# Fetches for the end placed behind the last weights, and scatters spread over the last gate and up products

**Profile.** How to read it: one execution, slowest core, us unless ns; L and a number is a source line. 1 busy time by engine, 2 the same in 40 slices (tenths; PEclk the granted TensorE clock), 3 DMA queues, 4 the chain that set the end, 5 groups by cost and what they waited for, 6 DMA issues and landing times.

```text
span 744.5 us, 11092 instructions
## 1 busy us (share of the span) xinstructions
PE 639.0 (86%) x3962; PEld 357.1 (48%) x3962; DVE 294.2 (40%) x876; ACT 147.7 (20%) x253; POOL 73.1 (10%) x109
## 2 busy tenths in 40 slices
PE   3589998697999999997989999999797689299392
PEld 3357775475974444553534554454333244046141
DVE  2429946234441244353433344344323033123145
ACT  3131113103512212121111122121202011012023
POOL 4000311901010010000100001001000001000000
PEclk9899999699799999999999999999989799699697
DMA  8999653943976999999999999999999999965932
GB/s 274 407 410 398 245 226 124 393 187 146 377 289 234 421 420 419 418 421 409 414 418 420 420 405 416 420 412 422 418 420 418 420 420 421 419 287 212 421 134 64
DMA packets 48107, 260.89 MB, mean 350 GB/s; under 512 B 6629, under 2 KB 10369, under 8 KB 23203
## 3 DMA queue, kind: packets, MB, share of 16 engines
q1 hardware_dynamic: 41750, 248.74, 82.5%
q0 software_dynamic: 5616, 10.42, 3.8%
q10 hardware_dynamic: 685, 1.01, 0.6%
HBM read 262.68 MB, written 4.16 MB: 358 GB/s over the span
## 4 chain that ended last, share of the span: by engine, by line
PE 59%; DMA 26%; SPq 7%; ACT 3%; DVE 2%; issue 2%; POOL 1%; DVEq 0%; ACTq 0%
PE gu_ps L1765 21%; DMA gu_w<-in_w_up 21%; PE y_ps L1797 8%; DMA w_in_sb<-in_w_in 5%; PE y_ps L1570 3%; PE gu_ps L1570 3%; PE bank L1698 3%; PE bank L1570 3%; SPq L530 2%; PE bank L1699 2%; PE gu_ps L1687 2%; PE bank L1512 2%; PE gu_ps L1512 2%; SPq L531 2%; PE y_ps L1512 2%
## 5 line engine op out<-in xcount | busy, mean ns | idle before, releaser
L1765 PE MATMUL gu_ps<-gu_w,xg 128*32 128x512 f32 (+2 forms) x1248 | 215.2, 629 | 41.0 <-DMA gu_w<-in_w_up 40.5
L1765 PEld LDWEIGHTS gu_ps<-gu_w,xg 128*32 128x32 f32 (+2 forms) x1248 | 71.1, 128 | 182.4 <-issue 182.4
L1797 PE MATMUL y_ps<-d_w,hidT 128*32 128x512 f32 (+2 forms) x624 | 105.8, 596 | 0.5 <-ACT hidT L829 0.5
L1202 DVE TENSOR_TENSOR hidg<-silg,gu_ps 128x256 f32<-128x256 f32 x30 | 18.5, 617 | 196.4 <-ACT silg L827 195.3
L1698 PE MATMUL bank<-scat,y_lo 128*128 128x288 f32 x232 | 75.1, 342 | 2.4 <-DVE acc L1363 2.3
L696 POOL DMA_INDIRECT x_rows<-h_rows,slot_i x30 | 32.1, 1070 | 443.6 <-DVE slot_v L1269 439.6
L1363 DVE TENSOR_TENSOR acc<-bank,acc 128x288 f32<-128x288 f32 x120 | 54.5, 457 | 46.6 <-PE bank L1699 42.8
L1699 PE MATMUL bank<-scat,y_hi 128*128 128x288 f32 x232 | 65.5, 297 | 0.0
L1284 DVE SCALAR_TENSOR_TENSOR y_lo<-y_ps,slot_v,y_hi 128x1024 fp32r<-128x1024 f32 x29 | 37.2, 1284 | 52.7 <-ACT y_hi L837 52.7
L837 ACT ACTIVATE y_hi<-y_ps,slot_v 128x1024 fp32r<-128x1024 f32 x29 | 32.3, 1114 | 123.8 <-PE y_ps L1797 123.8
L1797 PEld LDWEIGHTS y_ps<-d_w,hidT 128*32 128x32 f32 (+2 forms) x624 | 31.5, 122 | 50.1 <-issue 49.1
(11 more groups left out here) (368 smaller groups left out, 611.0 us busy)
## 6 DMA issues: line engine op xcount, KB each, us to landing
gu_w<-in_w_gate SPq DMA_DIRECT2D x64, 1024.0 KB, 15.5
gu_w<-in_w_up SPq DMA_DIRECT2D x64, 1024.0 KB, 20.1
d_w<-in_w_down SPq DMA_DIRECT2D x64, 1024.0 KB, 21.8
ada<-in_w_ada SPq DMA_DIRECT2D x6, 4096.0 KB, 20.7
w_in_sb<-in_w_in SPq DMA_DIRECT2D x1, 4608.0 KB, 30.4
w_out_sb<-in_w_out SPq DMA_DIRECT2D x1, 4096.0 KB, 17.7
w_in_sb<-in_w_in SPq DMA_DIRECT2D x1, 3072.0 KB, 37.7
x_keep<-xT SPq DMA_DIRECT2D x1, 1152.0 KB, 6.1
```

The costliest lines, as they stand in the source:

```text
L1765: ins = nc.tensor.matmul(gu_ps[rows_of_part[t], 0, :], tokens_of(step, t, k), gu_w[part.slot][:, :, k, :], start=(k == 0), stop=(k == C - 1))
L1797: ins = nc.tensor.matmul(y_ps[rows_of_part[t], cols], hidT[:, f, rows_of_part[t]], d_w[part.slot][:, f, cols], start=(f == 0), stop=(f == ...
```

**Starting point.**

- median of 3 runs: 748.89 us (747.68 to 750.21)
- profiled execution: 746.27 us, span 744.5 us
- TensorE matmuls busy: 639.0 us, 86% of the span
- VectorE busy: 294.2 us, 40%
- ScalarE busy: 147.7 us, 20%
- mean granted TensorE clock: 0.936
- DMA: 260.89 MB, mean 350 GB/s
- chain of waits: PE 59%, DMA 26%, SyncE's queue 7%

**Reference program.**

```python
x = x + g_m * (jnp.concatenate([ya, yb, yc], axis=-1) @ w_out)
h = rms_norm(x, norm_ffn_g) * (1 + sc_f) + sh_f
x = x + g_f * moe_ffn(h, ...)          # routed experts + shared expert
...
def expert_step(acc, ew):
    wg, wu, wd, g = ew
    hid = jax.nn.silu(x @ wg) * (x @ wu)
    return acc + (g[:, None] * (hid @ wd)).astype(acc.dtype), None
...
return rms_norm(x, final_norm_g), ...
```

**Modification.** SyncE's waits and fetches for gf_sb, xE and g_bc move from ahead of the last step's loads to behind them. TensorE scatters column block k of step 28 ahead of the k-th group of gate and up products of the last step, instead of all eight behind the second group. VectorE waits for xE ahead of its first add, and updates each block of xE right behind the add of that block, instead of all eight behind the last add.

```diff
--- before.py
+++ after.py
@@ -560,13 +560,6 @@
                     if h.load not in started:
                         started.append(h.load)
                         new.append(h.load)
-                if step is STEPS_L[L]:
-                    sp.wait_ge(y_full, early_last + 1)
-                    sp.dma_start(gf_sb[0:N_SEQ_ALL, :], gf_keep).then_inc(gf_in, 16)
-                    sp.dma_start(gf_sb[N_SEQ_ALL:N_SEQ_ALL + 1, :], b_ada[:, 5 * D:6 * D]).then_inc(gf_in, 16)
-                    sp.dma_start(xE[:, :, :], x_keep).then_inc(x_back, 16)
-                    sp.dma_start(g_bc[:, :], final_norm_g.rearrange("(o d) -> o d", o=1).broadcast_to([TT, D])
-                                 ).then_inc(g_bc_in, 16)
                 for load in new:
                     if load.follows_shared:
                         sp.wait_ge(psum_full, J.full("su1"))
@@ -579,6 +572,11 @@
                     elif load.after >= 0:
                         sp.wait_ge(y_full, load.after + 1)
                     load_d(load)
+            sp.wait_ge(y_full, early_last + 1)
+            sp.dma_start(gf_sb[0:N_SEQ_ALL, :], gf_keep).then_inc(gf_in, 16)
+            sp.dma_start(gf_sb[N_SEQ_ALL:N_SEQ_ALL + 1, :], b_ada[:, 5 * D:6 * D]).then_inc(gf_in, 16)
+            sp.dma_start(xE[:, :, :], x_keep).then_inc(x_back, 16)
+            sp.dma_start(g_bc[:, :], final_norm_g.rearrange("(o d) -> o d", o=1).broadcast_to([TT, D])).then_inc(g_bc_in, 16)
             yp, ys = y_prompt[0], y_sample.rearrange("b t d -> (b t) d")
             for a in range(2):
                 sp.wait_ge(y_made, a + 1)
@@ -1435,11 +1433,10 @@
 
             overflow_dve()
             spread(L)
+            dve.wait_ge(x_back, 16)
             for c in range(C):
                 add_event(LAST + c, c)
-            dve.wait_ge(acc_added, ADDS)
-            dve.wait_ge(x_back, 16)
-            for c in range(C):
+                dve.wait_ge(acc_added, LAST + c + 1)
                 nc.vector.scalar_tensor_tensor(xE[:, c, 0:SEQ], acc[:, c, 0:SEQ], mod[:, 5, c, 0:1], xE[:, c, 0:SEQ],
                                                ALU.mult, ALU.add).then_inc(xe_ready, 1)
             chain(nc.vector.tensor_tensor(tmps2[:, :, :, :], sample(acc), mod[:, 5, :, 1:].unsqueeze(3)
@@ -1884,12 +1881,10 @@
             pe.wait_ge(hidT_done, L)
             for part in parts:
                 pe.wait_ge(gu_in[part.slot], 32 * part.load.use + 32)
+            pe.wait_ge(y_lo_done, L)
+            pe.wait_ge(scat_done, L)
             for k in range(C):
-                if k == 2:
-                    pe.wait_ge(y_lo_done, L)
-                    pe.wait_ge(scat_done, L)
-                    for c in range(C):
-                        scatter(LAST + c, (L - 1,), c)
+                scatter(LAST + k, (L - 1,), k)
                 for t, part in enumerate(parts):
                     ins = nc.tensor.matmul(gu_ps[rows_of_part[t], 0, :], tokens_of(parts, t, k), gu_w[part.slot][:, :, k, :],
                                            start=(k == 0), stop=(k == C - 1))
```

**After the run.** Change in run time: -0.24%.

The changed kernel takes 746.99 us (median of 17 runs, 744.62 to 748.87) against 748.70 us before; ratio 0.9976, 95% interval 0.9965 to 0.9987. It is 1.7 us faster, where 10.9 us were forecast. The time lies outside the range of 735.0 to 742.0 us.

The account below looks back on a forecast made before the run. The prediction took TensorE's wait for step 29's late gate and up weights, held behind SyncE's 30.4 us wait, as the bound. Savings of 9.0 + 1.9 = 10.9 us gave 738.0 us, range 735.0 to 742.0.

Parts of the forecast that it names:

- The weights come free early: Step 29's expert weights: SyncE asks at about 655, gate and up land near 685; TensorE no longer waits 9.0 us.
- xE in near 698: End of SyncE's queue: xE lands near 698, behind gate and up weights near 685 and down weights near 695.
- The order that turns lateness into a stop: If weights start no earlier, xE lands near 711, delaying VectorE's first add and the third scatter: about 752 us; slower 0.03.
- Products and scatters in 11.7 us: TensorE, last step: 64 products 7.15 us plus 16 scatter matmuls about 2.1, plus 2.4 for low clock; before, 13.6 us.
- The 4.7 us: TensorE's clock should stay low for some 4.7 us after 696.25, adding 2.4 us to products and scatters.
- The 9.3 us: TensorE, last step: all 64 products (7.15 us) and 16 scatter matmuls (about 2.1) at the higher clock.
- the 1.9 us set down for the spread scatters: TensorE, last step: the saving of 1.9 us beside the 9.0 us wait, products and scatters taking 11.7 us, before 13.6.
- The end behind the products: The tail behind the last product, at 718.89 before the change, stays as it was.

**Why the change gave 1.7 us and not 10.9.**

**The main cause.** The change contains a gain of 8.9 us and a stop that takes most of it back. With only the fetches moved behind the last weights the kernel took 739.83 us against 748.76 before; with all of the change, 746.99. The difference is one wait: VectorE waits for xE (the residual, fetched back from HBM behind the last weights) ahead of its first add of step 28, the last step but one; xE now lands at 708.48, TensorE has two scatter banks, and it stands 5.54 us ahead of the third scatter. Within that stop the granted clock falls to 1.2 GHz once more, from 706.4 to 713.2, and the next two groups of one scatter and eight products take 2.65 and 2.15 us instead of 1.46, another 1.9 us. Together that is 7.4 us. It agrees with the run in which only the queue of the moved fetches differs: with the same orders and xE fetched through ScalarE's queue the kernel took 740.65 us, and counted from the end of step 28 in the profiled executions, 45.7 us to the end instead of 52.8.

**The weights come free early: right.** The forecast read SyncE's wait of 30.4 us, ahead of the fetches that the change moves, as what held the last weights. It went, the DMA's gap of ten microseconds filled, and TensorE no longer waited 9.04 us for weights, in the changed kernel and in the run with the moved fetches alone. The last gate and up weights landed at 693.1, not near 685, which TensorE, asking for them at 698.3, did not notice.

**xE in near 698: wrong, and the step that failed.** The forecast divided the bytes in the queue by the mean rate, and never set the arrival that came out beside the moment at which VectorE asks. VectorE waits for all 16 increments of xE's semaphore, one for each share of the transfer, so it is the last one that counts. The increments in the traces (us) show when they came; gate and up weights of an expert raise one semaphore, so their 32 increments stand together:

```text
transfer                    kernel                        first   middle  last
last gate and up weights    before                        700.9   703.0   705.2
last gate and up weights    changed                       679.7   685.1   693.1
last down weights           before                        713.2   713.6   715.1
last down weights           changed                       692.1   697.7   705.5
earlier down weights        before, ahead of the pause    658.8   665.3   671.1
xE                          before                        681.8   682.2   682.7
xE                          changed                       695.0   701.1   708.5
xE                          fetches on ScalarE's queue    686.2   686.5   687.2
```

Half of xE's shares were there at 701.1, in the execution that ran 2 us late, so the mean rate gives a fair middle and a false end. The last share came 7.4 us behind the middle. The kernel before had the same uneven shares ahead of SyncE's wait: the last down weights asked for before it landed over 12.3 us, and the DMA share was 0.30 at 665 to 667 and still 0.04 at 667 to 677. It did not matter there, because the queue ran dry while SyncE waited, and every transfer behind the pause landed within 2 us from its first share to its last, up to the last down weights. The change removed the pause, and with it the levelling. That a transfer runs on up to 16 engines that finish independently is also what the Trainium skill says, in "DMA: Bandwidth & Descriptors", section "Why a DMA increments its semaphore by 16 and not by 1"; the traces agree, with 13.5 us between xE's first and last increment.

**The order that turns lateness into a stop: named, and dismissed.** The forecast's way to a slower kernel was that VectorE's first add, and so the third scatter, waits for a late xE. It tied this to weights that do not start earlier, and gave a slower kernel 3 in 100. The wait came with weights that did start earlier. The mechanism was read right from the code; what was missing is that it has hardly any slack: VectorE asked at 699.3, and the forecast itself put xE at 698. With the eight adds freed from that wait the kernel took 742.93 us and the stop was gone; part of the gain was still lost there, as all updates of xE came behind the last spread scatter, and the way from the last product to the end grew from 25.5 to 29.1 us. With xE equally late but scatters and adds in the old order it took 739.83 us: there VectorE waited 1.90 us for xE in the shadow of the last 48 products.

**Products and scatters in 11.7 us: mis-sized.** The forecast summed 64 products and 16 scatter matmuls to 9.3 us at the higher clock, at the pace that each has in a row of its kind, and added 2.4 us for a clock that stays low for 4.7 us behind TensorE's other work. The 4.7 us came true (698.3 to 703.0 in the changed kernel), though the forecast names no row for them. The 9.3 us did not. In groups of one scatter and eight products each group takes 1.46 us, not 1.16, so eight take 11.7 us. Without the stop the stretch took 13.3 us (fetches on ScalarE's queue), which leaves 1.6 us for the low clock, and 13.4 us with the scatters in one block (the moved fetches alone). So the 1.9 us set down for the spread scatters did not exist. In one block the 16 scatter matmuls took 4.4 us (702.04 to 706.47), more than the 2.1 of their pace, and spreading gave as much back: eight times 0.57 us (1.46 - 0.89, where eight products in a row take 0.89), 4.6 us. The scatters spread and nothing else gave a ratio of 1.0012 (0.9998 to 1.0025): no gain. The Trainium skill, "TensorEngine Tiling (Array Packing)", section "Key Properties", says that changing the tiling mode drains TensorE. The changes cost about 0.3 us each here, but a delay like the one at the first scatter matmul (0.24 us to the next instead of 0.13) stands also where TensorE had waited and changed no tile, so no run here shows a drain by itself.

**The end behind the products: right.** From the last product to the end it is 25.5 us in the changed kernel and 25.6 before.

Why some of the 16 shares of a transfer fall behind the others is not shown by these runs.

**What to carry to other kernels.**

When a wait is removed from a queue, ask what the pause had done for the transfers behind it, and take a transfer's arrival at the end of a queue that never ran dry from its last share, not from bytes over mean rate. Before a wait for data moves ahead of work that does not need the data, count the buffers between that work and the engine that feeds it: here two banks made a late operand of VectorE into a stop of TensorE. Test the halves of a combined change alone: here one half held all of the gain, and the other gained nothing alone and took most of the gain back where the two met.

**What the runs showed of the hardware.**

- In a long backlog on one queue, the 16 shares of a 1 MB transfer landed 10.9 us apart from first to last (the first down weights of the last step in the changed kernel), growing to 13.4 us for the last ones. After a pause in which the queue ran dry, in the kernel before, the same four transfers landed over 1.8 to 1.9 us, and xE over 0.9 us.
- A second queue passed the backlog of the first: xE landed 10.2 us after it was asked for on ScalarE's queue, its shares 1.0 us apart, while SyncE's queue was full; at the end of SyncE's queue it took 26.8 us. It was not free: the last up weights landed 6.3 us behind the end of step 28 instead of 0.7 us. "DMA: Bandwidth & Descriptors" of the Trainium skill, section "Issuing engines are not separate DMA queues", says that such transfers share the same 16 engines and interleave; these numbers agree.
- A stop of 5.54 us cost TensorE 1.9 us more in the products behind it, at 1.2 GHz.
